# Mixer scan: output products grouped by operand shape across the heads, right-hand-side products of both halves of a tile issued together

## The edit

The products of `unit` and `vt` for the right-hand sides of both halves are issued at half 0, alternating between the halves head by head, into the two partition halves of bank 2; at half 1 only the product with the state is left to add. For the outputs, the 8 products with the state come first, and then the 8 products of `vt` and `unit`, where before one of each was issued for every head in turn. The set of products and their sizes are unchanged.

```diff
@@ -972,8 +972,12 @@
                         heads = [(h, h // 2, slice(HEAD * (h % 2), HEAD * (h % 2) + HEAD), slice(h * HEAD, (h + 1) * HEAD)) for h in range(RH)]
                         first = q % 4 == 0
 
-                        for h, c, hd, hv in heads:
-                            ins = pe.matmul(bank[2][hs, hv], unit[hs, h, 2, :], vt[hs, tt, hv], start=(h == 0), stop=(first and h == RH - 1))
+                        if half == 0:
+                            for h, c, hd, hv in heads:
+                                for own in (1, 0):
+                                    os = slice(own * CHUNK, (own + 1) * CHUNK)
+                                    ins = pe.matmul(bank[2][os, hv], unit[os, h, 2, :], vt[os, tt, hv], start=(h == 0),
+                                                    stop=(first and own == 0 and h == RH - 1))
                         if not first:
                             pe.wait_ge(S["state"], 3 * l + q % 4)
                             for c in range(NC):
@@ -989,11 +993,11 @@
                         ins.then_inc(S["u_mm"], 1)
                         if q:
                             pe.wait_ge(S["o_read"], q)
+                        if not first:
+                            for h, c, hd, hv in heads:
+                                pe.matmul(bank[5][hd, c * CHUNK:(c + 1) * CHUNK], state[:, c, h % 2, :], ar[:, c, tt, 1, hs], start=(c == 0), stop=False)
                         for h, c, hd, hv in heads:
-                            o = bank[5][hd, c * CHUNK:(c + 1) * CHUNK]
-                            if not first:
-                                pe.matmul(o, state[:, c, h % 2, :], ar[:, c, tt, 1, hs], start=(c == 0), stop=False)
-                            pe.matmul(o, vt[hs, tt, hv], unit[hs, h, 3, :], start=(first and c == 0), stop=False)
+                            pe.matmul(bank[5][hd, c * CHUNK:(c + 1) * CHUNK], vt[hs, tt, hv], unit[hs, h, 3, :], start=(first and c == 0), stop=False)
                         after(tt, 10 + 3 * half)
                         pe.wait_ge(S["u"], q + 1)
                         if q % 4 < 3:
```

## The program it belongs to

```python
def _rwkv7_scan(r, decay, k, v, kk, a):            # 8 heads of 64 features
    def step(state, inp):
        r_t, w_t, k_t, v_t, kk_t, a_t = inp
        sa = jnp.einsum("bhvk,bhk->bhv", state, -kk_t)
        state = (state * w_t[:, :, None, :]
                 + sa[..., None] * (kk_t * a_t)[:, :, None, :]
                 + v_t[..., None] * k_t[:, :, None, :])
        out = jnp.einsum("bhvk,bhk->bhv", state, r_t)
        return state, out
...
def _hybrid_mixer(x, w_in, ...):
    p = x @ w_in
    ...
    y_a = _rwkv7_branch(p_rwkv, ...)               # holds the scan
    ...
    return (g_a * y_a + g_b * y_b + g_c * y_c) @ w_out
```

## Baseline

| | |
|---|---|
| median of 3 runs | 2474.07 us (2473.86 to 2476.77) |
| profiled execution, its own time | 2474.79 us |
| its span in the trace | 2473.0 us |
| TensorE matmul busy | 2371.8 us, 96%, 17534 instructions |
| VectorE busy | 1724.9 us, 70% |
| ScalarE busy | 958.3 us, 39% |
| share of TensorE in the chain that ended last | 68% |
| granted TensorE clock, mean | 0.974 |

### Profiler output for the unedited kernel

The page is one execution under the profiler, slowest core; times in us unless marked ns, Lnnn a source line. Parts: engine busy times, 40 slices in busy tenths (PEclk is TensorE's granted clock), DMA queues, the critical chain, the costliest instruction groups (busy, mean ns, idle before and its releaser), DMA issues.

```text
span 2473.0 us, 42815 instructions
## 1 busy us (share of the span) xinstructions
PE 2371.8 (96%) x17534; PEld 2102.8 (85%) x17534; DVE 1724.9 (70%) x1887; ACT 958.3 (39%) x1165; POOL 6.4 (0%) x14
## 2 busy tenths in 40 slices
PE   8999989979999989999999999999999999999998
PEld 6899769977998679899998999998876899876997
DVE  4775267776763378879888798887455777565776
ACT  4324010024333246767667676675234100232000
POOL 0000000000000000000000000000000000000000
PEclk9999999988999989999999999999989999999999
DMA  5222335542322559889898898986421455321454
GB/s 201 104 104 103 119 137 187 187 146 94 120 100 90 204 189 345 334 326 338 336 344 335 324 339 334 345 336 244 166 102 52 156 189 187 131 85 68 174 187 151
DMA packets 68603, 495.18 MB, mean 200 GB/s; under 512 B 7584, under 2 KB 7712, under 8 KB 9104
## 3 DMA queue, kind: packets, MB, share of 16 engines
q1 hardware_dynamic: 67072, 485.57, 53.3%
q0 software_dynamic: 1424, 8.05, 0.9%
HBM read 492.54 MB, written 1.05 MB: 200 GB/s over the span
## 4 chain that ended last, share of the span: by engine, by line
PE 68%; DVE 5%; ACT 1%; issue 1%; DVEq 0%; ACTq 0%
PE wide L336 26%; PE wide L1072 15%; PE wide L1071 15%; PE wide L1167 1%; PE wide L1177 1%; PE wide L892 1%; PE wide L1369 1%; PE wide L1355 1%; PE wide L1150 1%; DVE ring_more_lo L2457 1%; PE wide L1318 0%; PE wide L727 0%; PE wide L1352 0%; DVE ring_hi L2455 0%; DVE ring_lo L2536 0%
## 5 line engine op out<-in xcount | busy, mean ns | idle before, releaser
L336 PE MATMUL wide<-ring_hi,xe_hi 128*128 128x256 f32 x1088 | 315.4, 290 | 7.1 <-DVE ring_more_lo L2457 7.1
L1072 PE MATMUL wide<-ring_hi,xe_lo 128*128 128x256 f32 x1088 | 305.5, 281 | 0.0
L336 PE MATMUL wide<-ring_hi,hT_hi 128*128 128x512 f32 x664 | 262.7, 396 | 2.5 <-DVE ring_lo L2536 2.5
L1072 PE MATMUL wide<-ring_hi,hT_lo 128*128 128x512 f32 x664 | 262.2, 395 | 0.0
L336 PE MATMUL wide<-xT_hi,ring_hi 128*128 128x256 f32 x864 | 244.4, 283 | 7.0 <-DVE xT_lo L2040 4.7
L2457 DVE TENSOR_TENSOR ring_more_lo<-ring_more,ring_hi 128x2048 fp32r<-128x2048 f32 x96 | 219.2, 2290 | 41.2 <-ACT ring_hi L1758 40.2
L2457 DVE TENSOR_TENSOR ring_lo<-ring,ring_hi 128x2048 fp32r<-128x2048 f32 x96 | 219.9, 2290 | 35.0 <-ACT ring_hi L1758 33.6
L1072 PE MATMUL wide<-xT_hi,ring_lo 128*128 128x256 f32 x864 | 244.2, 283 | 0.0
L1071 PE MATMUL wide<-xT_lo,ring_hi 128*128 128x256 f32 x864 | 244.0, 282 | 0.0
L336 PE MATMUL wide<-mix_xT_hi,mix_hi 128*128 128x256 f32 x768 | 229.4, 299 | 5.2 <-DVE xT_lo L2040 5.2
L1071 PE MATMUL wide<-xT_lo,mix_hi 128*128 128x256 f32 x768 | 221.3, 288 | 0.0
(11 more groups left out here) (459 smaller groups left out, 5097.0 us busy)
## 6 DMA issues: line engine op xcount, KB each, us to landing
ring<-in_weights SPq DMA_DIRECT2D x316, 1024.0 KB, 4.8
ring_more<-in_weights SPq DMA_DIRECT2D x120, 1024.0 KB, 4.8
xT<-in_weights SPq DMA_DIRECT2D x24, 1024.0 KB, 4.9
ln_row<-in_ln_rows POOLq DMA_DIRECT2D x4, 1024.0 KB, 6.2
x_tm<-in_x SPq DMA_DIRECT2D x1, 1024.0 KB, 5.9
qkT<-in_mem POOLq DMA_DIRECT2D x1, 1024.0 KB, 5.3
out<-x_tm SPq DMA_DIRECT2D x1, 1024.0 KB, 4.0
cst<-in_consts SPq DMA_DIRECT2D x1, 1009.5 KB, 11.9
```

Of the source, the lines that this page charges most:

```text
L336: ins = self.pe.matmul(out, lhsT, rhs, start=start, stop=stop)
L1072: return pe.matmul(out, lhsT[1], rhs[0], start=False, stop=stop)
```

## Measured

The edit saved 1.4% of the run time.

The kernel after takes 2441.22 us (median; 2439.7 to 2445.91), the one before 2475.42 us on the same chip: a ratio of 0.9862, 95% interval 0.985 to 0.9874, or 34.2 us less. The prediction was 2454 us, in a range of 2445 to 2464 us: the direction is right, the size is too small.

What follows compares the result with a forecast made beforehand. The prediction took TensorE to bound the kernel where the change acts. Right-hand sides 4.4, outputs 15 and clock 3, less 2 us of waits, gave 20 us less, so 2454 us, with a range of 2445 to 2464 us.

Steps and rivals of the forecast that it cites:

- That TensorE binds the scans, and that a shorter stream of products ends the kernel earlier: Scans: TensorE busy 17.40, 18.00 and 18.00 us in three 18 us stretches, so what products cost it is on the path.
- The right-hand sides, 4.4 us forecast: Right-hand sides: two halves of a tile go from about 2.2 to 1.1 us; four tiles give 4.4 us.
- The output products, 15 us forecast: Outputs: grouping by shape saves 2.2 to 2.8 us in each of six halves with a state, 15 us.
- The unmeasured piece: Outputs: the state products grouped, 128 rows, estimated at 0.65 to 1.2 us from the paces of other groups.
- That the products are slow because the shapes alternate, and not by themselves: Outputs: interleaved state and vt products cost 0.51 us a pair, 4.1 us for eight heads; vt alone about 0.65 us.
- The strongest case against a gain: Outputs: state products themselves slow, the rest becomes VectorE waits, time stays 2473 us; chance of within 0.2% 0.07.
- The clock, 3 us forecast: Scans: clock granted 0.91 and 0.81 in two stretches with slow pairs; a denser stream brings 3 us back.
- the sum of 20.4 us: Whole kernel: the forecast saving, 4.4 + 15 + 3 - 2, given in the prediction as 20 us.
- 2 us given back to waits: Scans: TensorE now and then waits for VectorE's copies of u or for the state, costing 2 us.

## Afterwards

### Why the time fell by more than was predicted

**The main cause.** In six halves of the scans (those that have a state) the output products alternated between a shape of 128 rows and one of 64 rows. At each change of shape the next product started only 0.26 us after the one before, and eight heads took 4.11 us at full clock; grouped, the same sixteen products take 1.23 us. That is 17.3 us. On top of it, TensorE's clock fell to 1.2 GHz at four of the six stretches before and at none after: 20.5 us at half speed, worth 10.2 us. Two more falls, in the mixing behind the scans, are gone too (3.4 us); that the grouping removed these isn't shown. Grouping the outputs alone took the kernel from 2475.4 to 2444.3 us. The joint right-hand sides add 4.3 us of shorter products; between the kernel with the outputs alone grouped and the one with both changes lie 3.0 us.

**That TensorE binds the scans, and that a shorter stream of products ends the kernel earlier: right.** In three stretches of 18 us it was busy for 17.4, 18.0 and 18.0 us before, and the same after, and shorter products and clock sum to 33.2 us against 33.3 us between the spans (in part by luck: for the other kernels the same sum is up to 4 us off).

**The right-hand sides, 4.4 us forecast: right.** Thirty-two instructions that alternate between the two corners of the array take 1.07 us, as sixteen in one corner did; 1.07 us is saved in each of four tiles, 4.3 us.

**The output products, 15 us forecast: right in kind, a little small.** The unmeasured piece was the pace of the 128-row products alone, put at 0.65 to 1.2 us for a half. It is 0.62 us, the pace of the 64-row ones, since products into the upper and the lower 64 columns overlap with 128 rows as well. So 17.3 us.

**That the products are slow because the shapes alternate, and not by themselves: right, and shown.** The strongest case against a gain was that the state products themselves are slow. With the alternation kept, but the vt product of each head issued one head later, so that no place in PSUM was written twice in a row, the stretch still took 3.61 us. With eight pairs of alternating products on constants, as pure extra work, it took 4.11 us again. The Trainium skill, TensorEngine Tiling (Array Packing), section Key Properties, states that a change of the tiling mode, and not of the tile alone, drains TensorE. The traces agree, and give the price: until the next shape starts, a block of one product, or of two that overlap, takes 0.26 us, and the grouped products advance by 0.08 us each (0.62 us for eight).

**The clock, 3 us forecast: this is the step that failed.** The prediction saw that the granted clock was 0.91 and 0.81 in two stretches of 18 us, took it that part of the slow pairs ran at half speed, priced these two falls itself at 1.6 and 3.4 us, and then counted 3 us for the whole kernel. It should have added up the whole of the scans and the mixing, where the granted clock was 0.96 over 375 us: 27.3 us at half speed, 13.7 us lost. And the place was wrong: of the 20.5 us at half speed that began at the alternating stretches only 3.4 us lay in these products, and 17.1 us in what follows them, mostly dense projection products. The clock gave back 10.7 us more than forecast there, less the 2.1 us that it took elsewhere; that is two thirds of the 12.8 us by which the 33.2 us measured exceed the sum of 20.4 us. The rest is the output products (2.3 us more) and the waits (2 us).

That alternating shapes bring the falls was tested with extra work of equal length: ten dense products (128 rows, 256 moving columns) behind the grouped ones, 4.23 us in each of six halves, gave no fall and 2468.2 us; sixteen small alternating ones, 4.11 us, brought falls at four of the six stretches and 2474.6 us. The profile shows TensorE busy all through both, with 1.00 and 0.74 granted in the same four microseconds. The Trainium skill, TensorE: Matmul & The Clock Gate, section "What's actually happening", says that the throttled state is the default and that activity releases it. The two kernels fit this in that the clock stayed up behind the dense products and fell at the slow ones or just behind them; what counts as activity there no run shows.

**2 us given back to waits: wrong, nothing was.** TensorE waits for VectorE once for 1.5 us and once for 0.6 us in each layer's scan and mixing, before and after.

**What stays open.** Before, two of the falls (6.8 us at half speed) were not at the output stretches but in the mixing behind the scans, after a wait of TensorE for VectorE. The wait is the same 1.5 us in the kernel after, and the falls are gone there and with ten dense extras, but are back with six dense extras, so what decides them wasn't settled. Nor was why only four of six alternating stretches had a fall, and with the right-hand sides alone put together only two; that kernel took 10.7 us less, of which its shorter products explain 4.3 us and the clock the rest, in parts of the kernel that weren't changed too. And the alternating extras differ from the dense ones in two ways, the change of shape and the small amount of work in the same time; no run tells which of the two brings the clock down.

### To carry to other kernels

Where small products of different row counts go into one accumulation, issue all of one shape, then all of the other, and alternate within a shape between the corners or column halves of the array. Read the cost of an alternation from the distances between starts, not from the busy share, which stays full. And price such a slow stretch twice: by its own length, and by the clock over the whole stage, summed, since most of what the clock costs can lie in the dense work behind it (17.1 of 20.5 us at half speed here).

### What the runs showed of the hardware

- A change between 64x64 and 128x64 products costs the same both ways: in the kernel before each product starts 0.26 us after the one of the other shape, and it did so too on constants, where every product was a group of its own.
- The clock can fall while the profile shows TensorE busy without a gap: 0.74 granted in four microseconds, the first three of them alternating products, all 4.00 us busy.
- Two products of the same shape into different column halves overlap at 128 rows as at 64: sixteen instructions took 0.62 and 0.61 us.
- Products of the two halves, on rows 0 to 63 and 64 to 127, overlap though they write into the same bank of PSUM (different partitions): 32 instructions in 1.07 us, as long as 16 in one corner.
